# Two feature passes of a hybrid layer pair: early starts, mid-block side work, raw output weights

## The edit

Three things. The tile buffers of a token pass that the feature pass may overlay are allocated first and released at once, the feature pass's buffers are put over them, and within the token pass's program its first weights and its whole input are loaded and split, and the first two of four token groups of the first two blocks are multiplied, before the barrier. In the second feature pass the sums and turns stand behind the second of the four groups of the next block instead of behind the fourth. The output weights are loaded unsplit during the neighbourhood attention and split at the start of the final phase, high parts on ScalarE and low parts on VectorE, ahead of their other work.

```diff
 def tile_pass_1(nc, d, g):
+    early = Early(nc, "p1")       # w_parts, xt, junk, xs, norm_gain, h_first and all PSUM
+    early.ctx.close()
+    next_ph = Phase(nc, "f1")
+    fp = FeaturePass(next_ph)
...
         def _(sp):
                 store(i)
+            sp.wait_ge(h_used, NT)
+            sp.wait_ge(hT_stored, 16 * NT)
+            fp.load_block(sp, d["w_fm1"], F1_FIRST[0], 0)
+            fp.load_input(sp, d["hT"], 0, 1)
+            fp.load_input(sp, d["hT"], 1, 2)
+            fp.load_block(sp, d["w_fm1"], F1_FIRST[1], 1)
             store_branch(NT - 1)
+            fp.load_input(sp, d["hT"], 2, 5)
...
             q_norm(NT - 1)
+            for b in range(2):
+                fp.split_weights(nc, pool, 0, b, first=True)
...
                 empty_rest(i)
+            fp.round_input(nc, act)
...
             qkT_outputs(NT - 1)
+            fp.rest_of_input(nc, dve)
...
             turn_qk(NT - 1)
+            for n in range(len(proj_free)):
+                pe.wait_ge(proj_free[n], NT)
+            fp.project_first(nc, pe, 0, 2)
     ph.close()
+    return next_ph, fp
...
-    def project(self, nc, pe, j, b):
+    def project(self, nc, pe, j, b, halfway=None):
         pe.wait_ge(self.w_ready[b], j + 1)
         pe.wait_ge(self.p_free[b], j)
         for n in range(T // BANK):
             last = self.project_group(nc, pe, b, n)
+            if halfway and n == 1:
+                halfway()
...
 # tile_pass_2, the same; its sync engine:
             tiles(sp, tile)
+            fp.load(sp, d["w_fm2"], 0, 0)
+            fp.load_input(sp, d["x2T"], 0, 1)
+            fp.load_input(sp, d["x2T"], 1, 2)
+            fp.load(sp, d["w_fm2"], 0, 1)
             move(NT - 1)
+            fp.load_input(sp, d["x2T"], 2, 4)
             sp.wait_ge(slot_stored, 16 * (NT + 1))
+            fp.load_input(sp, d["x2T"], 4, 5)
...
 # feature_pass_1 and feature_pass_2
-            fp.project_first(nc, pe)
+            fp.project_first(nc, pe, 2)
...
 # feature_pass_2
                 with pe.Fori(first, end) as j:
-                    project(j, 1)
-                    second(j, 0)
-                    project(j + 1, 0)
-                    second(j, 1)
+                    project(j, 1, lambda: second(j, 0))
+                    project(j + 1, 0, lambda: second(j, 1))
...
-            empty_qk(0, 0)
-            with act.Fori(0, FIRST_V - 1) as j:
-                empty_qk(j, 1)
-                rms(j, 0)
-                empty_qk(j + 1, 0)
-                rms(j, 1)
...
+            with act.Fori(0, FIRST_V) as j:
+                for b in range(2):
+                    empty_qk(j, b)
+                    rms(j, b)
...
 class OutWeights:
-        self.parts = [self.ph.sb(part, [P, KB, DM], F32R) for part in ("high", "low")]
-        self.staging = [self.ph.sb(f"staging{b}", [P, DM]) for b in range(2)]
+        self.w, self.loaded = self.ph.sb("w", [P, KB, DM]), [self.ph.sem(f"w{k}_in") for k in range(KB)]
...
 # final_pass
+            for k in range(KB):                  # ScalarE, ahead of its first tile
+                act.wait_ge(out_weights.loaded[k], 16)
+                nc.scalar.activation(w_parts[0][:, k], w[:, k], ACT.Copy).then_inc(w_high_ready, 1)
...
+            def low_weights(first, end):         # VectorE, ahead of its first tile
+                for k in range(first, end):
+                    dve.wait_ge(w_high_ready, k + 1)
+                    nc.vector.tensor_tensor(w_parts[1][:, k], w[:, k], w_parts[0][:, k], ALU.subtract).then_inc(w_ready, 1)
...
-            pe.wait_ge(out_weights.ready, KB)
+                        pe.wait_ge(w_ready, k + 1)     # before each k's matmuls
```

More of the change, by code:

```diff
@@ L48, with __init__, sb, ps @@
 PASSES = ((0, 0), (0, 1), (1, 0))
+class Early:
+    def __init__(self, nc, name):
+        self.nc, self.name, self.ctx = nc, name, ExitStack()
+    def sb(self, name, shape, dt=F32):
+        return self.ctx.enter_context(self.nc.sbuf_tensor(f"{self.name}_{name}", shape, dt))
+    def ps(self, name, shape, dt=F32):
+        return self.ctx.enter_context(self.nc.psum_tensor(f"{self.name}_psum_{name}", shape, dt))
 class Phase:
@@ L138, in consts_phase @@
     ph.close()
+F1_FIRST = (20, 0)
 def tile_pass_1(nc, d, g):
     ph = Phase(nc, "p1")
-    sb, ps, sem = ph.sb, ph.ps, ph.sem
+    sb, sem = ph.sb, ph.sem
     NQ = 12
-    w_parts = [sb(f"w_{part}", [P, KB, 4 * BANK], F32R) for part in ("high", "low")]
+    early = Early(nc, "p1")
+    w_parts = [early.sb(f"w_{part}", [P, KB, 4 * BANK], F32R) for part in ("high", "low")]
+    xt, junk, xs, norm_gain = (early.sb(n, [P, DM]) for n in ("xt", "junk", "xs", "norm_gain"))
+    h_first = [early.sb(f"h_{part}", [P, KB, P], F32R) for part in ("high", "low")]
+    p_xT = early.ps("xT", [P, KB, P])
+    p_proj = [early.ps(f"proj{n}", [P, BANK]) for n in range(4)]
+    p_mix, p_qkT = early.ps("mix", [P, BANK]), early.ps("qkT", [P, BANK // P, P])
+    early.ctx.close()
+    next_ph = Phase(nc, "f1")
+    fp = FeaturePass(next_ph)
     with ExitStack() as while_weights_load:
@@ L153, in tile_pass_1 @@
     v_out, c_out = sb("v_out", [P, GW]), sb("c_out", [P, 2 * GW])
-    xt, junk, xs = sb("xt", [P, DM]), sb("junk", [P, DM]), sb("xs", [P, DM])
-    norm_gain = sb("norm_gain", [P, DM])
     x_sq, x_var, x_rstd = sb("x_sq", [P, 1]), sb("x_var", [P, 1]), sb("x_rstd", [P, 1])
     h_slot = sb("h_slot", [P, KB, P])
-    h_first = [sb(f"h_{part}", [P, KB, P], F32R) for part in ("high", "low")]
     uv_first, vn, v2 = sb("uv", [P, 2 * GW]), sb("vn", [P, GW]), sb("v2", [P, GW])
@@ L166, in tile_pass_1 @@
     qkT_out = sb("qkT_out", [P, 2, NQ // 2, P], F32R)
-    p_xT = ps("xT", [P, KB, P])
-    p_proj = [ps(f"proj{n}", [P, BANK]) for n in range(4)]
-    p_mix, p_qkT = ps("mix", [P, BANK]), ps("qkT", [P, BANK // P, P])
     p_qkT_rest = p_mix[:, 2 * P:4 * P].rearrange("p (k t) -> p k t", t=P)
@@ L545, in load_input, with round_input, rest_of_input @@
             sp.dma_start(self.x[:, :, lo:hi], x_dram.rearrange("(k p) t -> p k t", p=P)[:, :, lo:hi]).then_inc(self.x_in[n], 16)
-    def round_input(self, nc, act):
-        for n, (lo, hi) in enumerate(self.PIECES):
+    def round_input(self, nc, act, first=0, end=len(PIECES)):
+        for n in range(first, end):
+            lo, hi = self.PIECES[n]
             act.wait_ge(self.x_in[n], 16)
             nc.scalar.activation(self.x_parts[0][:, :, lo:hi], self.x[:, :, lo:hi], ACT.Copy).then_inc(self.x_high_ready, 1)
-    def rest_of_input(self, nc, dve):
-        for n, (lo, hi) in enumerate(self.PIECES):
+    def rest_of_input(self, nc, dve, first=0, end=len(PIECES)):
+        for n in range(first, end):
+            lo, hi = self.PIECES[n]
             dve.wait_ge(self.x_high_ready, n + 1)
@@ L577, in project_group, with project_first @@
         return last
-    def project_first(self, nc, pe):
-        for n in range(T // BANK):
+    def project_first(self, nc, pe, first=0, end=T // BANK, second_free=None):
+        for n in range(first, end):
             pe.wait_ge(self.x_ready, n + 2)
@@ L585, in project_first @@
                     pe.wait_ge(self.w_ready[b], 1)
+                    if b == 1 and second_free:
+                        pe.wait_ge(*second_free)
                 last = self.project_group(nc, pe, b, n)
@@ L737, in third_part, with feature_pass_1 @@
         dve.drain().then_inc(self.args_ready, 1)
-def feature_pass_1(nc, d, g):
-    ph = Phase(nc, "f1")
+def feature_pass_1(nc, d, g, ph, fp):
     sb, sem = ph.sb, ph.sem
@@ L746, in feature_pass_1 @@
     out = [sb(f"out{b}", [P, T]) for b in range(2)]
-    fp = FeaturePass(ph)
     gates = Gates(ph, nc, d)
@@ L782, in store @@
                 sp.dma_start(dst[at * P:(at + 1) * P, :], out[b][:]).then_inc(stored[b], 16)
[L784 to L787, removed]
             sp.dma_start(conv_w[:], d["conv_w"]).then_inc(const_in, 16)
@@ L839, in _ @@
             last.then_inc(pads_ready, 1)
[L840 to L843, removed]
+            gates.build(pool)
+            for i in range(2, N):
+                fp.split_weights(nc, pool, i // 2, i % 2)
         @block.scalar
@@ L869, in silu_of_work @@
                 nc.scalar.activation(out[i % 2][:], work[:], ACT.Silu).then_inc(out_ready[i % 2], 1)
-            fp.round_input(nc, act)
             for i, (kind, *_) in enumerate(blocks):
@@ L914, in shift @@
                 dve.drain().then_inc(padded_free[b], 1)
-            fp.rest_of_input(nc, dve)
             gates.first_part(dve)
@@ L1759, in tile_pass_2 @@
     ph = Phase(nc, "p2")
-    sb, ps, sem = ph.sb, ph.ps, ph.sem
+    sb, sem = ph.sb, ph.sem
     MB = 5 * GW // P
     PAIRS = NT // 2
-    w_parts = [sb(f"w_{part}", [P, MB, DM], F32R) for part in ("high", "low")]
-    staging = [sb(f"staging{b}", [P, DM]) for b in range(2)]
-    y, yT, z, mix = sb("y", [P, 6 * P]), sb("yT", [P, 4, P]), sb("z", [P, 12, P]), sb("mix", [P, 12, P])
+    early = Early(nc, "p2")
```

(77 more changed lines are left out.)

## The computation

```python
# first block
h = rms_norm(x, norm_g)
proj = h @ w_in                       # split into the groups' columns
...
x = x + concatenate([y * silu(z) for y, z in branches], -1) @ w_out
# second block
xn = rms_norm(x, norm_g_2) * (1 + scale) + shift
f_in, f_gate, q, k, v, na_gate = split(xn @ w_in_2)
q, k = rms_norm(heads(q), q_norm_g), rms_norm(heads(k), k_norm_g)
f_out = fourier(f_in, w_four) * silu(f_gate)
na_out = neighbourhood_attention(q, k, v, ...) * silu(na_gate)
out = x + gate * (concatenate([f_out, na_out], -1) @ w_out_2)
```

## Baseline

| | |
|---|---|
| time, median of 3 runs | 4019.42 us (4016.54 to 4032.18) |
| profiled execution: its time, its span | 4049.8 us, 4048.1 us |
| mean granted TensorE clock | 0.897 |
| PE busy | 3381.8 us (84%) |
| DVE, ACT, POOL busy | 1472.1, 882.1, 711.6 us |
| high part of output weights, ScalarE, L2399 | 8 x 1.04 us, all inside the neighbourhood attention |
| final phase, first matmul of L2540 | at 3856.6 us, 15 us behind the phase's first load |

### Profiler output for the unedited kernel

How to read it: one execution, slowest core, us unless ns; L and a number is a source line. 1 busy time by engine, 2 the same in 40 slices (tenths; PEclk the granted TensorE clock), 3 DMA queues, 4 the chain that set the end, 5 groups by cost and what they waited for, 6 DMA issues and landing times. The chain is left out here.

```text
span 4048.1 us, 40140 instructions
## 1 busy us (share of the span) xinstructions
PE 3381.8 (84%) x14729; PEld 2542.3 (63%) x14729; DVE 1472.1 (36%) x2457; ACT 882.1 (22%) x1380; POOL 711.6 (18%) x741
## 2 busy tenths in 40 slices
PE   5849997999979896335995996888998787899899
PEld 2638885888856664122894885666787333566577
DVE  0024333132216665657351222464000100667533
ACT  1032221111113332211122233211001100455400
POOL 1052222112111211001244221101111000111021
PEclk7679998999979998567696998999999899899999
DMA  5343334222252331033003565122211114765375
GB/s 165 106 140 96 96 94 138 78 66 78 78 125 53 85 72 49 31 74 81 5 12 100 163 185 171 52 81 90 84 68 64 62 31 120 151 138 119 75 209 156
DMA packets 311052, 388.90 MB, mean 96 GB/s; under 512 B 86196, under 2 KB 242868, under 8 KB 295876
## 3 DMA queue, kind: packets, MB, share of 16 engines
q1 hardware_dynamic: 294880, 382.92, 33.0%
q10 hardware_dynamic: 16016, 3.95, 0.6%
HBM read 251.15 MB, written 135.66 MB: 96 GB/s over the span
## 5 line engine op out<-in xcount | busy, mean ns | idle before, releaser
L574 PE MATMUL f_psum_out<-f_x_high,f_w_high 128*128 128x512 f32 x1440 | 571.0, 396 | 96.2 <-DVE f_x_low L557 51.8
L574 PE MATMUL f_psum_out<-f_x_low,f_w_high 128*128 128x512 f32 x1440 | 568.0, 394 | 0.0
L574 PE MATMUL f_psum_out<-f_x_high,f_w_low 128*128 128x512 f32 x1440 | 567.5, 394 | 0.0
L574 PEld LDWEIGHTS f_psum_out<-f_x_high,f_w_high 128*128 128x128 f32 x1440 | 275.5, 191 | 161.6 <-issue 67.2
L574 PEld LDWEIGHTS f_psum_out<-f_x_high,f_w_low 128*128 128x128 f32 x1440 | 275.1, 191 | 58.4
L574 PEld LDWEIGHTS f_psum_out<-f_x_low,f_w_high 128*128 128x128 f32 x1440 | 275.6, 191 | 57.4
L1314 PE MATMUL nbr_psum_o<-nbr_probT,nbr_v 128*128 128x512 f32 (+3 forms) x576 | 238.2, 495 | 0.2 <-ACT nbr_probT L1365 0.2
L450 PE MATMUL p_psum_proj<-p_w_high,p_h_high 128*128 128x512 f32 x512 | 208.7, 408 | 21.8 <-POOL p_w_low L269 12.5
L450 PE MATMUL p_psum_proj<-p_w_high,p_h_low 128*128 128x512 f32 x512 | 202.9, 396 | 0.0
L450 PE MATMUL p_psum_proj<-p_w_low,p_h_high 128*128 128x512 f32 x512 | 202.8, 396 | 0.0
L565 POOL CAST f_w_high<-f_w 128x1024 fp32r<-128x1024 f32 x45 | 46.7, 1038 | 867.9 <-PE f_psum_out L574 532.6
(11 more groups left out here) (510 smaller groups left out, 6249.1 us busy)
## 6 DMA issues: line engine op xcount, KB each, us to landing
f_w<-in_w_fm SPq DMA_DIRECT2D x45, 512.0 KB, 5.7
ada_w<-in_w_ada SPq DMA_DIRECT2D x6, 2048.0 KB, 17.5
scratch_qkmT<-p_qkT_out SPq DMA_DIRECT2D x32, 384.0 KB, 4.7
scratch_z1T<-f_out SPq DMA_DIRECT2D x10, 1024.0 KB, 4.8
p_z<-scratch_z1T SPq DMA_DIRECT2D x16, 640.0 KB, 5.9
p_xt<-in_x SPq DMA_DIRECT2D x16, 512.0 KB, 4.0
p_staging<-in_w_tok SPq DMA_DIRECT2D x8, 1024.0 KB, 5.8
scratch_hT<-p_h_slot SPq DMA_DIRECT2D x16, 512.0 KB, 3.2
```

Of the source, the lines that this page charges most:

```text
L574: last = nc.tensor.matmul(self.p_out[b][:, at], self.w_parts[b][w_part][:, k, :], self.x_parts[x_part][:, k, at], start=(k == 0 and i == 0 ...
```

## On the chip

New time over old: 0.9766, so faster.

| | before | after |
|---|---|---|
| time, median | 4025.31 us (4016.54 to 4032.18, 4 runs) | 3939.18 us (3928.15 to 3943.49, 4 runs) |
| profiled execution: time, span | 4049.8, 4048.1 us | 3937.27, 3935.6 us |
| PE busy | 3381.8 us | 3340.1 us |
| mean granted TensorE clock | 0.897 | 0.909 |

The ratio is 0.9766, with a 95% interval from 0.9738 to 0.9793; the medians differ by 86 us. The two profiled executions differ by more, 112.5 us. One phase explains most of the rest: the RWKV chunks, whose code is the same, last 219 us in the one profile and 201 in the other at a granted clock of 0.84 and 0.92, and between 194 and 219 us over the profiles of this study. Why they differ is not shown.

What follows compares the result with a forecast made beforehand. TensorE was taken to bound the kernel wherever the change touches, so its idle time was added up: 39 + 14 + 16 - 3 = 66 us, 4019 - 66 = 3953 us, range 3928 to 3986.

Steps and rivals of the forecast that it cites:

- the waits: Second feature pass: TensorE waits 31.2 us for ScalarE's root and 7.7 us for turned blocks; nearly all 39 us go.
- the clock: Second feature pass: granted clock 0.93 costs some 15 us; if stalls lower it, most returns; 14 us counted, including turned blocks.
- the neighbourhood attention: The attention phase: left unchanged in the forecast, so no gain or loss was counted.
- the final phase: Start of the final phase: eight copies of 1.04 us and subtractions precede the first tile; 3 us lost.
- The boundaries: Ahead of the two feature passes: of 51.8 us TensorE idle time, earlier loads save 8 us at each, 16 together.
- the second 8: Second boundary, ahead of the second feature pass: 8 us gained, half of the 16 us for both boundaries.

## Review

### Why the prediction was right, and which of its terms were off

The prediction said 3953 us, 66 us less than 4019; measured were 86 us less (4025.31 to 3939.18 us), within the range that was given, 3928 to 3986 us. The direction and the main mechanism were right. The 20 us that were missing lie in the waits (3 us), the clock (6), a token pass that the prediction did not mention (4), the neighbourhood attention (6) and the final phase (2).

The main cause of the measured outcome is that TensorE no longer stalls between the blocks of the second feature pass. With the sums and turns moved to mid-block alone, the kernel took 3970.88 us against 4030.20, which is 59 of the 86 us. (These sums and turns are TensorE's small follow-up products on the block before; ScalarE or VectorE must work on their result before that block's half of the buffer is free again.)

**Waits in the second feature pass, 39 us predicted, 42 measured.** The prediction let half a block of matmuls cover TensorE's waits for ScalarE's root and for the turned blocks. Idle time in the pass fell from 44.3 to 2.2 us. The step held: of these waits 36.7 us went, and 2.2 us stayed at the first sums, whose root no half block covers. It had left out a 5.5 us wait for the weights of one of the blocks that are turned, whose load stands on the sync engine behind the store of the last normalised key. That wait went too in every kernel with the sums in mid-block, where the normalisation comes half a block earlier.

**The clock behind the stalls, 14 us predicted, 20 measured.** That the clock falls because of the stalls was an inference from a mean of 0.93 over the query and key blocks, and it held; its size was too small, because the turned blocks have stalls as well and little was counted for them. The same matmuls took 533.8 us before and 513.7 after, and the clock of the whole pass rose from 0.96 to 1.00. In the kernel before, every run of matmuls at the low clock in this pass begins at a stall or a few matmuls behind one. What a long stall costs can be read from the timeline of the kernel before. ScalarE copies, squares and then takes the root, with two table loads of 1.28 us on the way:

```profile
2610.95 1.28 ACT L2090 ACT_TABLE_LOAD   x1 [23.92 <-PE f_psum_out L574]
2612.24 1.88 ACT L2090 ACTIVATE f_row<-f_psum_out 128x2048 f32<-128x2048 f32 x1
2614.01 1.87 ACT L2091 ACTIVATE f_work<-f_psum_out 128x2048 f32<-128x2048 f32 x1
2615.97 1.28 ACT L2096 ACT_TABLE_LOAD   x1
2617.27 1.97 ACT L2096 ACTIVATE f_work<-f_psum_out,eps 128x2048 f32<-128x2048 f32 x1
```

and TensorE, which has waited 5.13 us for it, goes on like this:

```profile
2619.41 0.77 PE L574 MATMUL f_psum_out<-f_x_high,f_w_high 128*128 128x512 f32 x1 [5.13 <-ACTq L2097]
2619.98 0.63 PE L574 MATMUL f_psum_out<-f_x_low,f_w_high 128*128 128x512 f32 x1
2620.40 0.63 PE L574 MATMUL f_psum_out<-f_x_high,f_w_low 128*128 128x512 f32 x1
...
2622.11 0.63 PE L574 MATMUL f_psum_out<-f_x_high,f_w_high 128*128 128x512 f32 x1
2622.54 0.47 PE L574 MATMUL f_psum_out<-f_x_low,f_w_high 128*128 128x512 f32 x1
2622.85 0.40 PE L574 MATMUL f_psum_out<-f_x_high,f_w_low 128*128 128x512 f32 x1
2623.08 0.39 PE L574 MATMUL f_psum_out<-f_x_high,f_w_high 128*128 128x512 f32 x1
```

The matmuls start 0.42 us apart at first (2619.98 to 2620.40) and 0.23 us apart later (2622.85 to 2623.08): the two levels of the clock, 1.2 and 2.4 GHz. Seven of them at the low one cost 7 x 0.2 = 1.4 us on top of the 5.13 (an estimate from these rows). That the length of a stall matters for this was shown by putting stalls back into the new place: with TensorE waiting for the root in mid-block, eight stalls of 2.1 us, seven of them new, brought 14.7 us of idle time and 4 us more of busy time back (3958.85 us), and matmuls at the low clock stood behind one of the eight; with two idle copies ahead of each root the stalls became 6.0 to 7.3 us, and the pass lost another 36 us of idle time and 15 us to the clock (4004.01 us), with matmuls at the low clock behind all eight. The Trainium skill, on the page "TensorE: Matmul & The Clock Gate", section "HAM oscillation — how this bites in real kernels", describes a kernel whose groups of matmuls are parted by waits for DMA, and which starts each group at the low clock. The trace of the kernel before agrees behind its six stalls of 3.9 us and more; the clock made up 20.1 of the 62.2 us by which the pass became shorter.

**The boundaries, 16 us predicted, 16 measured, and 4 us beside them not foreseen.** The prediction let the loads ahead of each feature pass start earlier, and put the barrier into the middle of the first blocks. With the early starts alone the kernel took 4005.68 us against 4030.20, 24.5 us less. The stretches around the two boundaries gave 10 and 6 us, where 8 and 8 were predicted: the sum fits in part by luck, as the second 8 was worked out from no row of its own. In the kernel after, the idle time ahead of the first product fell by 15.0 us at the first boundary, as forecast, and by 11.4 at the second, and the waits in the middle of the first blocks took 3.6 and 2.8 us of it back. The reason given for the wait there, that the barrier waits for the last piece of input to be split, was off: at the first boundary that piece was ready at 703.98 us and TensorE done with its half at 703.51, and at the second GpSimd's constant behind the barrier was the last to come. The 4 us more come from the first token pass, whose matmuls run a little faster, since its buffers now lie at other addresses; with only the order of allocation changed its products took 411.5 us instead of 416.9.

**The final phase, 3 us lost predicted, 1 lost; the neighbourhood attention, predicted unchanged, 6 gained.** Here the prediction missed a step: it put the attention at nothing and gave no reason. With the split of the output weights eight GpSimd subtractions of 2.37 us leave the attention. GpSimd also makes the diagonals that TensorE needs, and in the kernel before three of them begin only when a subtraction ends. With the weights loaded raw and nothing else changed, TensorE's wait for the diagonals fell from 8.9 to 2.1 us, and the stretch from 378.6 to 372.2 us. In the final phase the eight copies and subtractions stand almost wholly beside the loads of the first tile; its first product with the output weights comes 1 us later, where 3 were allowed. By the times alone (4025.50 against 4030.20 us) this part is not distinguishable from zero.

Together, by stretches: 62 + 16 + 4 + 6 - 1 = 87 us, against 86 in the times. The two agree more closely than single profiles warrant.

### What to carry to other kernels

Where an engine hands a buffer back and forth with TensorE, put the hand-over in the middle of the next block of matmuls and not at its end: if the other half of the block lasts longer than the round trip, that is covered, and the clock is kept as well, which was a third of what that move gained here. When you price a stall, read the matmuls behind it too: the three stalls of 5.13 us in the kernel before had 7 to 12 matmuls at the low clock behind them, so that each cost some 6.5 to 7.5 us (an estimate, at 0.2 us a matmul). When you give work to an engine that is mostly idle, or take work off it, look at what else it has to do: GpSimd was busy 52 of 379 us in the attention, and three of its eight subtractions still made TensorE wait 6.8 us.

### What the runs showed of the hardware that was not expected

Short and long stalls differ. In four traces (before, early starts alone, and the two with the stall put back), each of the 19 stalls of 3.9 to 7.4 us in the second feature pass was followed by 7 to 14 matmuls at the low clock, and only 6 of the 21 stalls of 2.1 to 2.6 us. Over all eight traces it is each of 31 long ones (3.7 to 7.4 us) and 14 of 35 short ones. Whether a short one lowers the clock can change between kernels with the same code around it: the stall of 2.2 us at the first sums did so with the sums moved alone and not in the kernel after.

The order of allocation moved a token pass by 1%: the same matmuls in the same order, from buffers at other SBUF addresses, took 24.8 us a tile instead of 24.94 and 25.26 in turn. The tiles in turn use two copies of some buffers, the matmuls' input among them, which suggests, but does not show, that it matters which addresses are used together. The Trainium skill, on the page "SBUF — State Buffer", section "SBUF: two separate sides", says that TensorE's reads wait for no other engine. If that holds, the difference comes from elsewhere, and no run here shows from where.
